# A cap on the weight transfers in flight, and single-chunk transfers for the last 48 chunks, in an eight-core decoder layer

**Trace summary.** How to read it: one execution, slowest core, us unless ns; L and a number is a source line. 1 busy time by engine, 2 the same in 40 slices (tenths; PEclk the granted TensorE clock), 3 DMA queues, 4 the chain that set the end, 5 groups by cost and what they waited for, 6 DMA issues and landing times.

```text
span 1291.5 us, 11029 instructions; the slowest of 8 cores (1285.4 to 1291.5 us)
## 1 busy us (share of the span) xinstructions
PE 1123.0 (87%) x4680; PEld 503.5 (39%) x4680; DVE 283.4 (22%) x442; ACT 271.0 (21%) x434; POOL 8.4 (1%) x14
## 2 busy tenths in 40 slices
PE   4899999999899999999999999899998666766766
PEld 1344444444446444444444544465343222222221
DVE  3121112111211232222222222386432000000000
ACT  3312112211221121222222222375432000000000
POOL 0000000000000000000000000000000000000000
PEclk9999999999999999999999999999999889888889
DMA  9999999999999999999999999999999999999997
GB/s 294 336 338 337 342 341 334 343 344 343 334 341 343 339 334 342 343 340 332 343 343 333 345 341 344 338 314 345 343 345 343 338 342 345 345 343 343 336 340 269
DMA packets 45793, 435.16 MB, mean 337 GB/s; under 512 B 5088, under 2 KB 5552, under 8 KB 8112
## 3 DMA queue, kind: packets, MB, share of 16 engines
q1 hardware_dynamic: 45744, 434.45, 98.8%
HBM read 433.91 MB, written 0.52 MB: 336 GB/s over the span
## 4 chain that ended last, share of the span: by engine, by line
DMA 70%; PE 28%; DVE 1%; ACT 0%; SPq 0%; issue 0%; DVEq 0%
DMA raw<-weights 48%; DMA raw_late<-weights 14%; PE ps L1073 14%; PE ps L1089 7%; DMA raw_late<-w_out 6%; PE ps L1041 4%; DMA raw<-w_out 2%; PE ps L1026 1%; PE ps L1097 1%; ACT w_hi L538 0%; DVE w_lo L721 0%; PE ps L1230 0%; PE ps L1114 0%; PE ps L1118 0%; PE ps L1221 0%
## 5 line engine op out<-in xcount | busy, mean ns | idle before, releaser
L1073 PE MATMUL ps<-raw,own 128*64 128x512 f32 x1736 | 432.3, 612 | 65.0 <-DMA raw<-weights 63.4
L721 DVE TENSOR_TENSOR w_lo<-raw,w_hi 128x512 fp32r<-128x512 f32 (+1 forms) x234 | 183.0, 788 | 627.8 <-ACT w_hi L538 627.5
L538 ACT ACTIVATE w_hi<-raw 128x512 fp32r<-128x512 f32 (+1 forms) x234 | 163.6, 706 | 637.8 <-DMA raw<-weights 615.0
L1089 PE MATMUL ps<-w_hi,act 128*128 128x512 f32 x768 | 262.1, 422 | 0.4 <-DVE w_lo L721 0.3
L1073 PEld LDWEIGHTS ps<-raw,own 128*64 128x64 f32 x1736 | 104.0, 136 | 251.8 <-issue 154.1
L1089 PEld LDWEIGHTS ps<-w_hi,act 128*128 128x128 f32 x768 | 135.1, 195 | 170.5 <-DVE w_lo L721 103.4
L1089 PE MATMUL ps<-w_lo,act 128*128 128x512 f32 x384 | 150.9, 393 | 0.0
L1041 PE MATMUL ps<-w_hi,act 128*80 128x512 f32 x256 | 73.9, 411 | 11.4 <-DVE w_lo L721 8.8
L1089 PEld LDWEIGHTS ps<-w_lo,act 128*128 128x128 f32 x384 | 74.7, 194 | 14.0
L1073 PE MATMUL ps<-raw,nsa 128*64 128x512 f32 x160 | 41.5, 666 | 18.3 <-DMA raw<-weights 18.3
L1041 PEld LDWEIGHTS ps<-w_hi,act 128*80 128x80 f32 x256 | 36.8, 154 | 49.6 <-issue 16.9
(11 more groups left out here) (145 smaller groups left out, 457.0 us busy)
## 6 DMA issues: line engine op xcount, KB each, us to landing
raw<-weights SPq DMA_DIRECT2D x192, 1280.0 KB, 20.1
raw<-weights SPq DMA_DIRECT2D x30, 2048.0 KB, 25.2
raw_late<-weights SPq DMA_DIRECT2D x20, 2048.0 KB, 24.7
raw<-weights SPq DMA_DIRECT2D x16, 1072.0 KB, 24.0
raw<-weights SPq DMA_DIRECT2D x16, 1024.0 KB, 18.5
raw_late<-w_out SPq DMA_DIRECT2D x6, 2048.0 KB, 27.3
raw<-w_out SPq DMA_DIRECT2D x6, 2048.0 KB, 26.8
x<-x_t SPq DMA_DIRECT2D x8, 512.0 KB, 19.3
```

The source lines that it names most:

```text
L538: a.activation(w_hi[:, hi_place(c)], within(raw, raw_late, *split_columns(c)), ACT.Copy).then_inc(hi_done, 1)
L721: v.tensor_tensor(within(w_lo, lo_late, *columns), within(raw, raw_late, *columns), up(w_hi[:, hi_place(c)]), ALU.subtract).then_inc(split ...
L1073: m = mm(ps[bank_rows(n), bank, :], tokens, rows[:, n * BANK:(n + 1) * BANK], start=k.first, stop=k.last)
L1089: m = mm(ps[:, KVBANK + t, :], act[:, t, k.kv_kt, :, half], w, start=(k.kv_kt == 0 and i == 0), stop=(k.kv_kt == KT - 1 and i == 2))
```

**Timings so far.**

| what | value |
|---|---|
| time, median of 3 runs | 1293.43 us (1291.62 to 1294.87) |
| profiled execution | 1293.34 us |
| span of its slowest core (core 3) | 1291.5 us |
| spans of the 8 cores | 1285.4 to 1291.5 us |
| TensorE matmul busy | 1123.0 us, 87% of the span |
| VectorE, ScalarE busy | 283.4 us, 271.0 us |
| moved by DMA | 435.16 MB, mean 337 GB/s |
| transfers of the weight queue, share of 16 DMA engines | 98.8% |

**Task.**

```python
h = rms_norm(x, norm_g)
proj = h @ w_in                       # 4096 x about 19,500
pool_u, pool_z, q, nsa_z, kc, vc, ks, vs, kw, vw, nsa_g, merge_g = jnp.split(proj, split_points(), axis=-1)
pool_out = pool_mixer(pool_u, pool_w, pool_scale) * jax.nn.silu(pool_z)
...
nsa_out = o * jax.nn.silu(nsa_z)      # o: compressed, selected and window attention, gated
gm = jax.nn.sigmoid(merge_g.reshape(B, T, N_MERGE, D_MODEL) + merge_bias)
y = gm[:, :, 0] * (pool_out @ w_pool_up) + gm[:, :, 1] * (nsa_out @ w_nsa_up)
return x + (y.astype(x.dtype) @ w_out)
```

**Change tried.**

`LAST_ONES` goes from 8 to 48: the last 48 chunks of the stream come singly. The stream is then 228 transfers of two, 52 of four, 4 of two and 48 of one, 332 in all. From the transfer with index 9 on, SyncE waits for a landing before it issues transfer `m`: that of `m - 3` if `m` has two chunks, of `m - 2` if it has four, of `m - 4` if it has one. The order, the bytes and the arithmetic stay. The places in the ring of the last 48 chunks follow from the new sizes.

```diff
-FIRST_DEEP, LAST_PAIRS, LAST_ONES = START[B_US[1]], 8, 8
+FIRST_DEEP, LAST_PAIRS, LAST_ONES = START[B_US[1]], 8, 48
...
-assert all(FIRSTS[m - LANDED + 1] <= SENT_FREE[m] for m in range(LANDED, SENT))
+IN_FLIGHT = [{1: 4, 2: 3, 4: 2}[n] for n in COUNTS]
...
             for m in range(SENT):
                 if SENT_FREE[m]:
                     sp.wait_ge(weights_free, SENT_FREE[m])
+                if m > X_PIECES:
+                    sp.wait_ge(*landed(FIRSTS[m - IN_FLIGHT[m]]))
```

**Estimate beforehand.** The prediction took the weight stream to bound the kernel throughout. Its sum was 1293.4 + 0 - 1.5, about 1292 us, 8 times in 10 between 1283 and 1301.

**Outcome.** About level: a run takes 0.49% more time than it did.

The kernel with the change takes 1299.73 us (median of 11 runs, 1296.87 to 1303.66), the kernel before, beside it, 1294.06 us. The ratio is 1.0049, with a 95% interval of 1.0033 to 1.0064: slower by about 6.3 us. The profiled execution took 1298.93 us; its slowest core is core 4 with a span of 1297.1 us, and the cores lie between 1287.9 and 1297.1 us.

A forecast was written before the change was run, and what follows sets the result against it.

The forecast's parts named there:

- The weight stream bounds the kernel: Whole kernel: DMA engines busy 1.00 of the time, so time is bytes over rate plus a short end; bytes unchanged.
- the depth that was worked out: Issuing queue: about five pairs and four transfers of four in flight become three and two.
- the cap removes only time that transfers spend queued, so it costs nothing: Waits of the issuing queue: 7.7, 6.1 or 4.6 us of work stay queued, so it should not run dry; 0 us.
- 1.8 us for a start: Issuing queue: a 128 KB store's 1.8 us from issue to landing was taken as upper bound for starting a new transfer.
- more single transfers cost nothing: End of the stream: 40 more singles cost nothing visible, since the stretch holding the earlier eight runs at 341 GB/s.
- The rival that the prediction named: Transfers of four: quick engines run dry, 0.3 us for each of 52, about 1308 us; slower overall given 0.27.
- The gain of 1 to 2 us expected from engines held closer together: End of the stream: last transfers may land 1 or 2 us earlier; entered the sum as -1.5 us.

**Why the prediction was wrong.**

The kernel became 0.49% slower (about 6.3 us); 1292 us had been forecast as the likeliest, a little faster than before.

**What was right.** The weight stream bounds the kernel, so the time is bytes over rate plus a short end. The cap has the depth that was worked out: a pair lands 11.6 us after its issue instead of 20.1 us. The steady stretch of transfers of four, two in flight, loses nothing: 89 MB take 258.8 us after and 259.0 us before. Nothing behind the last landing changed.

**The step that failed: the cap removes only time that transfers spend queued, so it costs nothing.** The sum took what is left in the queue when the awaited landing comes (7.7 us of pairs, 6.1 us of a four, 4.6 us of singles), subtracted 1.8 us for a start, the time of a lone 128 KB store, and put the cap at 0 because something was left each time. That treats the 16 DMA engines as one. A landing counts only when the slowest of the 16 is done, and the trace of before has their signals for one transfer 9.05 us apart in the median and up to 12.6 us. That lead is more than the two pairs that the cap leaves queued, and the cap takes it away: with three pairs in flight the distance is 4.25 us.

**The main cause of the 0.49% is this cap.** With the waits for landings alone, and 8 single chunks as before, the kernel took 1.0042 of the time before (1.0020 to 1.0065), about 5.4 of the 6.3 us. It isn't the wait instructions: the same waits on landings seven pairs, five fours or twelve singles ahead gave 1.0010 (0.9993 to 1.0028), with the engines 10.2 us apart. And it grows steeply as less is left in the queue: with two pairs in flight instead of three the distance fell to 1.43 us and the time rose by 4.3% (3.8 to 4.7%).

**How far the mechanism is shown.** With two pairs in flight it is: one pair of 3.9 us was left each time, twice the 1.9 us of a store, and still the first packet of a transfer took 0.62 us on an engine, behind a gap of 0.064 us, where with waits seven pairs back on the same chip it took 0.50 us behind 0.008 us; the other packets took 0.48 us in both. The lost time stands where an engine starts its next transfer, so 1.8 us was no upper bound for what has to be covered. Where the cap began only with the transfers of four, it met engines up to 12 us apart, and between 840 and 880 us, where the stream goes over from pairs to fours, their busy share was 0.90 in the mean of the cores, where before had 0.97. In the change itself this isn't seen: with three pairs in flight first packets take 0.49 to 0.50 us as before, and the share between 840 and 880 us is 0.97 as before. What is seen are longer packets behind it, 0.80 instead of 0.76 us for 16384 bytes between 880 and 900 us, at a DMA share of 1.00. That the cap costs the time is shown; that it does so through quick engines that run dry is not shown for the change.

The Trainium skill, in DMA: Bandwidth & Descriptors, under "Why a DMA increments its semaphore by 16 and not by 1", says that the engines of one DMA finish independently and that the semaphore counts them. The trace agrees, with 16 signals up to 12.6 us apart in one transfer of the kernel before.

**Where it was lost.** By the packets of the two traces, 1.4 us went at the pairs, 1.9 us at the handover from pairs to transfers of four, 3.9 us in the last 25 MB. At the handover the kernel with the cap alone moves 325 GB/s between 880 and 900 us, in the mean of its cores, where the kernel with the 48 single chunks alone moves 344 and before 345. With the cap beginning only at the handover the pairs ahead of it won back 2.7 us, the handover lost 3.5 us against the kernel with the 48 single chunks alone, and the kernel took 1.0052 of the time before (1.0032 to 1.0072).

**The second failed step: more single transfers cost nothing.** The 40 more singles were put at nothing visible, since the stretch that was taken to hold the eight singles of before ran at 341 GB/s. That stretch was misread. The eight single chunks of before are issued between about 1250 and 1272 us but land some 25 us later, so the 341 GB/s between 1250 and 1280 us were mostly those of larger transfers. Single chunks move 4096 bytes a packet instead of 16384. With the last 48 chunks single and no cap, the last 25 MB took 75.1 us instead of 73.2 us (on two chips); the whole kernel, at 1.0013 (0.9991 to 1.0035), doesn't tell this from nothing. With the last 256 chunks single and no cap the kernel took 1.0084 (1.0070 to 1.0098), at 333 instead of 343 GB/s between 1000 and 1180 us, which comes to 1.7 us for 40 chunks. The cap's 5.4 us and these 1.7 us make 7.1 us, beside the 6.3 us measured (4.3 to 8.3).

In the Trainium skill, DMA: Bandwidth & Descriptors, under "Why small descriptors are slow (HBM only)", a packet costs a fixed 3 cycles or so beside one cycle for each 32 bytes. An estimate from this alone: 131 cycles for 128 of data at 4096 bytes, 515 for 512 at 16384, so 1.7% between them. The direction agrees; the run with 256 single chunks shows 2.9% (333 beside 343 GB/s), and the measurement decides.

**The rival that the prediction named** was engines that don't progress evenly and quick ones that run dry behind a capped queue. It had the direction and the uneven engines right, and with two pairs in flight the waiting too. It put the loss at the transfers of four, 0.3 us each, and the time at 1308 us. The steady fours lost nothing; the loss lay at the pairs, the handover and the end. The gain of 1 to 2 us expected from engines held closer together did not come: they were held together, and the last data landed later.

**What stays open.** Why the packets between 880 and 900 us take 0.80 instead of 0.76 us under the cap of three pairs and two fours isn't settled; they are longer at every place in a transfer, and with the full change all 8 cores are slower there (318 to 334 GB/s, 340 to 349 before), so something that the cores share is a candidate that no run tested. Why engines held at a distance of 2.0 us cost nothing in the steady fours but 1.9 us in the last 25 MB, where the 40 more single chunks play no part, isn't settled either; with the cap alone those 25 MB took from 73.1 to 78.0 us on the cores of one execution. And how much of the cost of two pairs is the lead of the quick engines and how much a start under load that takes longer than the 1.9 us of a 128 KB store stays open: no run measured such a start by itself.

**What to carry to other kernels.**

When a stream is bound by its DMA rate, a wait for an earlier landing is a wait for the slowest of 16 engines. That something is left in the queue when the wait ends, and that it is more than the start of a lone small transfer takes, doesn't make the wait free: with one pair of 3.9 us left the kernel lost 4.3%, with two pairs or one four left 0.4%, and with waits on landings seven pairs or five fours back nothing measurable (0.1%, -0.07 to 0.28). Place a transfer in the trace by its landing, not by its issue, before taking a rate from a stretch: behind a deep queue the two lie 25 us apart.

**What the hardware showed that was not expected.**

- The engines of one queue drift: the 16 landing signals of one transfer lie 9.05 us apart in the median between 400 and 820 us, and up to 12.6 us.
- A DMA share of 0.99 went with 316 GB/s and one of 1.00 with 339 GB/s. The rate tells what the share hides: with two pairs in flight most of the missing time was in the first packet of each transfer on each engine, 0.62 instead of 0.50 us.
- Packets of 4096 bytes cost about 3% of the rate of packets of 16384 bytes (333 beside 343 GB/s).
